# The up half of the MLP moved from float32 products to split high and low products, with up running two steps ahead of down

## What was changed

The chunks of `w_up` are split on the chip: ScalarE copies a chunk to a `float32r` high part in one of three new buffers, and VectorE writes chunk minus high part back over the chunk as the low part. `x1_scaled` is kept as high and low columns side by side (2 x 132). An up step is now 8 products of the high weights with all 264 columns and 8 products of the low weights with the 132 high columns. ScalarE copies the second half of the result out of PSUM, VectorE adds the first half to it, and a second VectorE operation applies ReLU and square. The down half stays in float32. Up runs two steps ahead of down, and the squares of x1 have moved to another place.

```diff
 OUT_CHUNKS = [("w_out", n * P) for n in range(KD)]
-FFN_CHUNKS = [("w_up", 0)] + [c for f in range(NF) for c in ([("w_up", (f + 1) * P)] if f + 1 < NF else []) + [("w_down", f * P)]]
+AHEAD = 2
+FFN_CHUNKS = [("w_up", f * P) for f in range(AHEAD)] + [c for f in range(NF) for c in ([("w_up", (f + AHEAD) * P)] if f + AHEAD < NF else []) + [("w_down", f * P)]]
...
         big = [place(f"weights{n}", A0 + n * 1024, 1024) for n in range(NBIG)]
+        late_low = [place(f"late_low{n}", A2 + 10350 + n * 1024, 1024, F32R) for n in range(2)]
+        big_low = [place(f"weights_low{n}", A0 + n * 1024, 1024, F32R) for n in range(NBIG)]
...
-        xg2 = view(place("x1_scaled", A1 + 1056, KD * OWN), 0, k=KD, t=OWN)
-        x1sq = view(place("x1_squares", A1 + 2112, KD * OWN), 0, k=KD, t=OWN)
+        xg2 = view(place("x1_split", A1 + 1056, 2 * KD * OWN, F32R), 0, k=KD, s=2, t=OWN)
+        y2 = view(place("x_scaled", A1 + 1056, KD * OWN), 0, k=KD, t=OWN)
+        x1sq = view(place("x1_squares", V_AT[1] + 1024, KD * OWN), 0, k=KD, t=OWN)
+        NHIGH = 3
+        high = [place(f"up_high{n}", V_AT[1] + 2080 + n * 1024, 1024, F32R) for n in range(NHIGH)]
...
-        LOW = {"ring": ring_low, "ak": ak_low}
+        LOW = {"ring": ring_low, "ak": ak_low, "big": big_low, "late": late_low}
...
             dve.tensor_tensor(x1[:, j, :], PS[:, 2 + j // 2, j % 2 * OWN:(j % 2 + 1) * OWN], xown[:, j, :], ALU.add).then_inc(on("x1_ready"), 1)
+            for i in [j - 1] * (j > 0) + [j] * (j == KD - 1):
+                dve.wait_ge(on("x_high"), KD - 1 + i + 1)
+                dve.scalar_tensor_tensor(xg2[:, i, 1, :], x1[:, i, :], gffn[:, i:i + 1], xg2.bitcast(F32)[:, i, 0, :],
+                                         ALU.mult, ALU.subtract).then_inc(on("x1_scaled"), 1)
 
         @part("out_slot", "act")
         def _(act, j):
             act.wait_ge(on("x1_ready"), j + 1)
-            act.activation(xg2[:, j, :], x1[:, j, :], ACT.Copy, scale=gffn[:, j:j + 1]).then_inc(on("x1_scaled"), 1)
+            act.activation(xg2[:, j, 0, :], x1[:, j, :], ACT.Copy, scale=gffn[:, j:j + 1]).then_inc(on("x_high"), 1)
...
+        def high_of(f):
+            return high[f % NHIGH]
+
+        @part("up_split", "act")
+        def _(act, f):
+            act.wait_ge(*loaded("w", M_UP[f]))
+            if f >= NHIGH:
+                act.wait_ge(on("up_psum"), f - NHIGH + 1)
+            else:
+                act.wait_ge(on("head_out"), H)
+            act.activation(high_of(f), chunk(M_UP[f]), ACT.Copy).then_inc(on("ring_high"), 1)
+
+        @part("up_split", "dve")
+        def _(dve, f):
+            m = M_UP[f]
+            dve.wait_ge(on("ring_high"), len(SPLIT) + f + 1)
+            dve.tensor_tensor(LOW[SLOT[m][0]][SLOT[m][1]], chunk(m), high_of(f).bitcast(F32), ALU.subtract).then_inc(on("ring_low"), 1)
+
         @part("up", "sync")
         def _(sp, f):
-            for m in (M_UP[f], M_DOWN[f - 1] if f else None):
-                if m is not None and m >= M_OUT + NLATE:
+            for m in [M_UP[f]] + [M_DOWN[f - AHEAD]] * (f >= AHEAD):
+                if m >= M_OUT + NLATE:
                     load(sp, m)
 
         @part("up", "pe")
         def _(pe, f):
             m = M_UP[f]
-            if f < 2:
+            if f >= 2:
+                pe.wait_ge(on("hidden"), 2 * f - 3)
+            else:
                 pe.wait_ge(on("x1_ready"), 2 * f + 2)
-            if f >= 2:
-                pe.wait_ge(on("hidden_relu"), f - 1)
-            pe.wait_ge(*loaded("w", m))
-            w = by_k(chunk(m))
+            pe.wait_ge(on("ring_high"), len(SPLIT) + f + 1)
+            out = PS[:, 2 + f % 2, 0:2 * OWN].rearrange("p (s t) -> p s t", s=2)
+            wh, wl = by_k(high_of(f)), by_k(LOW[SLOT[m][0]][SLOT[m][1]])
             for k in range(KD):
                 if f == 0:
                     pe.wait_ge(on("x1_scaled"), k + 1)
-                mm = pe.matmul(PS[:, 2 + f % 2, 0:OWN], w[:, k], xg2[:, k, :], start=(k == 0), stop=(k == KD - 1))
+                pe.matmul(out, wh[:, k], xg2[:, k, :, :], start=(k == 0), stop=False)
+            pe.wait_ge(on("ring_low"), len(SPLIT) + f + 1)
+            for k in range(KD):
+                mm = pe.matmul(out[:, 0, :], wl[:, k], xg2[:, k, 0, :], start=False, stop=(k == KD - 1))
             mm.then_inc(on("up_psum"), 1)
 
         @part("up", "act")
         def _(act, f):
             act.wait_ge(on("up_psum"), f + 1)
             if f >= 2:
-                act.wait_ge(on("hidden"), f - 1)
-            act.activation(rel[f % 2], PS[:, 2 + f % 2, 0:OWN], ACT.Relu).then_inc(on("hidden_relu"), 1)
+                act.wait_ge(on("hidden"), 2 * f - 3)
+            act.activation(rel[f % 2], PS[:, 2 + f % 2, OWN:2 * OWN], ACT.Copy).then_inc(on("hidden_relu"), 1)
 
         @part("up", "dve")
         def _(dve, f):
             dve.wait_ge(on("hidden_relu"), f + 1)
             if f >= 3:
                 dve.wait_ge(on("down_psum"), f - 2)
-            dve.tensor_tensor(hid[f % 3], rel[f % 2], rel[f % 2], ALU.mult).then_inc(on("hidden"), 1)
+            dve.tensor_tensor(hid[f % 3], PS[:, 2 + f % 2, 0:OWN], rel[f % 2], ALU.add).then_inc(on("hidden"), 1)
+            dve.wait_ge(on("hidden"), 2 * f + 1)
+            dve.scalar_tensor_tensor(hid[f % 3], hid[f % 3], 0.0, hid[f % 3], ALU.max, ALU.mult).then_inc(on("hidden"), 1)
...
-        def _(sp):
-            load(sp, M_DOWN[NF - 1])
+        def _(sp, f):
+            if f >= NF - AHEAD:
+                load(sp, M_DOWN[f])
 
         @part("down", "pe")
         def _(pe, f):
             m = M_DOWN[f]
             pe.wait_ge(*loaded("w", m))
-            pe.wait_ge(on("hidden"), f + 1)
+            pe.wait_ge(on("hidden"), 2 * f + 2)
...
-        TIMELINE += [("up", 0)]
+        TIMELINE += [("up", f) for f in range(AHEAD)]
         for f in range(NF):
-            TIMELINE += [("up", f + 1)] * (f + 1 < NF) + [("down", f)] + [("mlp_factor",)] * (f == 4)
+            TIMELINE += [("up", f + AHEAD)] * (f + AHEAD < NF) + [("down", f)] + [("mlp_factor",)] * (f == 4)
+        first = TIMELINE.index(("out_slot", 0))
+        TIMELINE[first:first] = [("up_split", f) for f in range(NHIGH)]
+        for f in range(NHIGH, NF):
+            TIMELINE.insert(TIMELINE.index(("up", f - NHIGH)) + 1, ("up_split", f))
```

More of the change, by code:

```diff
@@ L1891, in _ @@
                 dve.wait_ge(on("down_psum"), NF + n)
-                y = xg2[:, js, :]
+                y = y2[:, js, :]
                 link(dve, "dve_order", dve.tensor_tensor(y, PS[:, b, 0:w * OWN].rearrange("p (j t) -> p j t", t=OWN),
@@ L2050, in run @@
             for step, *args in TIMELINE:
-                if (step, name) in STEPS and not (step == "down" and name == "sync" and args[0] != NF - 1):
-                    STEPS[step, name](eng, *(() if step == "down" and name == "sync" else args))
+                if (step, name) in STEPS:
+                    STEPS[step, name](eng, *args)
         @block.sync
```

## The program it belongs to

```python
D_MODEL = 1024
D_FF = 4 * D_MODEL
...
    x = x + mix.astype(x.dtype) @ w_out
    u = rmsnorm(x, g_ffn) @ w_up
    x = x + jnp.square(jax.nn.relu(u)) @ w_down
```

## The kernel as it stood

| | |
|---|---|
| time, median of 2 runs | 479.71 us (478.53 to 480.89) |
| profiled execution, span of the slowest core (core 1) | 478.3 us |
| spans of the 8 cores | 466.1 to 478.3 us |
| TensorE busy, share of the span | 441.8 us, 92% |
| VectorE, ScalarE busy | 194.7 us (41%), 127.1 us (27%) |
| share of the chain that ended last: TensorE / lines 1832 (up) and 1866 (down) | 77% / 12% each |
| 400 to 425 us: TensorE, VectorE, ScalarE busy; granted clock; DMA share, GB/s | 25.00, 2.07, 1.97 us; 1.00; 0.86, 294 |
| 450 to 465 us: the same | 15.00, 1.18, 1.12 us; 1.00; 0.00, 1 |
| split of one 128x1024 chunk in the projections: high part on ScalarE (line 538), low part on VectorE (line 543) | 1044 ns, 1219 ns |
| last sum of the output projection on VectorE (line 1795); first record of the first up product | starts at 353.85 us; 353.54 us |

### Profiler output for the unedited kernel

One profiled execution on the slowest core, in us unless ns is written; L12 is line 12 of the kernel. 1 busy time (PEld: TensorE's weight loads), 2 busy tenths in 40 slices (PEclk: granted clock), 3 DMA queues, 4 the chain that ended last, 5 costly groups with the idle time before them and its releaser, 6 DMA issues.

```text
span 478.3 us, 8243 instructions; the slowest of 8 cores (466.1 to 478.3 us)
## 1 busy us (share of the span) xinstructions
PE 441.8 (92%) x3488; PEld 414.5 (87%) x3488; DVE 194.7 (41%) x460; ACT 127.1 (27%) x222; POOL 41.6 (9%) x69
## 2 busy tenths in 40 slices
PE   3799995999999999999897996999999999999994
PEld 3698984999999999989887763778899999999993
DVE  4786499661201582324687245424220100000005
ACT  3852631442211662222401023323020000000012
POOL 0000000200001110002030024331050000000000
PEclk9799996899999999999998996989999999999998
DMA  7948200004000142447232559989289988887001
GB/s 182 321 123 306 33 1 3 1 0 177 1 0 7 44 134 89 137 126 266 53 118 71 172 117 264 293 253 361 87 254 358 352 287 292 294 293 247 1 0 47
DMA packets 25912, 73.72 MB, mean 154 GB/s; under 512 B 5475, under 2 KB 9703, under 8 KB 25236
## 3 DMA queue, kind: packets, MB, share of 16 engines
q1 hardware_dynamic: 25876, 73.20, 47.2%
HBM read 71.26 MB, written 1.92 MB: 153 GB/s over the span
## 4 chain that ended last, share of the span: by engine, by line
PE 77%; DVE 11%; DMA 8%; ACT 1%; issue 1%; POOL 1%; SPq 1%; DVEq 0%; POOLq 0%
PE PS L1832 12%; PE PS L1866 12%; PE PS L399 8%; PE PS L400 8%; PE PS L401 8%; PE PS L461 5%; DMA bias_of_own_pairs<-bias_by_dist 4%; PE PS L1626 4%; PE PS L1772 3%; PE PS L1601 2%; DMA x_raw<-in_x 2%; DVE hgrn_scores L1385 2%; DVE conv_k L718 1%; PE PS L639 1%; DMA bias_head<-bias_of_own_pairs 1%; DVE wv_low L619 1%
## 5 line engine op out<-in xcount | busy, mean ns | idle before, releaser
L399 PE MATMUL PS<-wv_high,x_low 128*128 128x384 f32 (+1 forms) x168 | 56.1, 334 | 3.2 <-DVE gate_f L500 2.2
L400 PE MATMUL PS<-wv_low,x_high 128*128 128x384 f32 (+1 forms) x168 | 54.6, 325 | 0.0
L401 PE MATMUL PS<-wv_high,x_high 128*128 128x384 f32 (+1 forms) x168 | 54.6, 325 | 0.0
L1847 DVE TENSOR_TENSOR hidden<-hidden_relu 128x132 f32<-128x132 f32 x32 | 9.5, 296 | 99.7 <-ACT hidden_relu L1840 99.7
L1832 PE MATMUL PS<-x_scaled,weights 128*128 128x132 f32 x400 | 48.9, 276 | 0.0
L1832 PEld LDWEIGHTS PS<-x_scaled,weights 128*128 128x128 f32 x400 | 46.9, 190 | 0.0
L461 PE MATMUL PS<-x_own,ring 128*128 128x132 f32 (+1 forms) x320 | 41.3, 284 | 5.1 <-DVE keys L513 2.7
L400 PE MATMUL PS<-x_low,ring_high 128*128 128x342 f32 (+1 forms) x144 | 46.0, 319 | 0.0
L401 PE MATMUL PS<-x_high,ring_high 128*128 128x342 f32 (+1 forms) x144 | 46.0, 319 | 0.0
L1866 PE MATMUL PS<-hidden,weights 128*128 128x132 f32 x368 | 45.2, 276 | 0.0
L461 PEld LDWEIGHTS PS<-x_own,ring 128*128 128x128 f32 x320 | 39.2, 196 | 6.0 <-DVE out_gates L524 2.8
(11 more groups left out here) (389 smaller groups left out, 728.1 us busy)
## 6 DMA issues: line engine op xcount, KB each, us to landing
weights<-in_w SPq DMA_DIRECT2D x56, 512.0 KB, 5.7
ring<-in_w SPq DMA_DIRECT2D x30, 512.0 KB, 4.2
x_raw<-in_x SPq DMA_DIRECT2D x8, 514.0 KB, 9.6
late_slot<-in_w SPq DMA_DIRECT2D x8, 512.0 KB, 5.4
bias_head<-bias_by_distance SPq DMA_DIRECT2D x8, 448.0 KB, 5.5
wv_raw<-in_wv SPq DMA_DIRECT2D x2, 1536.0 KB, 10.5
ak_slot<-in_w SPq DMA_DIRECT2D x4, 512.0 KB, 6.3
cache_keys_T<-in_cache_k_T SPq DMA_DIRECT2D x1, 1792.0 KB, 7.5
```

The lines of the kernel that those rows point to most:

```text
L399: pe.matmul(out, ll, rh, start=(n == 0), stop=False)
L400: pe.matmul(out, lh, rl_, start=False, stop=False)
L401: mm = pe.matmul(out, lh, rh, start=False, stop=(n == len(terms) - 1))
```

## Timing with the edit

Slower: a run takes 0.67% more time than it did.

The kernel takes 483.46 us (median) after the change and 480.24 us before it in the same comparison: a ratio of 1.0067, 95% interval 1.0052 to 1.0081. It got slower by 3.2 us, 0.7%.

The account below looks back on a forecast made before the run. The prediction took TensorE to bound the MLP stage, with weights ahead. It summed 479.7 us + 2 (32 longer up steps) + 1 (one wait for x1) = 482.7, said 482 us, range 474 to 488.

Parts of the forecast that it names:

- the handover: From output projection to MLP: first up step needs x1's eighth slice 0.7 us earlier, gets it 0.5 later, waits about 1 us.
- The bound: MLP stage: TensorE sets the time, its records filling every window at clock 1.00; weights arrive ahead, no traffic from 450 us.
- The narrow products: Up step: eight 132-column products go at the pace of their 128-column weight loads, 0.110 us each, 0.88 us together.
- halved arithmetic: Up step, 132-column products: their halved arithmetic goes to waste, as each product already waited as long for its weights.
- The length of a load: Up step: loading 128 weight columns takes about 107 ns, from recorded loads of 188 ns (128 columns) and 84 ns (4).
- The size of the step: Up step: 0.98 + 0.88 = 1.86 us, 0.06 us more than before, about 2 us over 32 steps.
- three splits that VectorE does first: Start of the MLP stage: VectorE first does three low parts, 3.7 us, before sum and low part of each x1 slice.
- Off the path: MLP stage: a chunk's split, 1.04 us on ScalarE and 1.22 on VectorE per 3.6 us step pair, is covered by two steps' lead.
- The other side: Up step: narrow products go by columns at 0.06 us, step 1.46 us, saving 11 us: 469 us; faster by over 2%: chance 0.15.

## Review

### Why the prediction was right

It said 482 us (its sum 482.7), about the same, and that is what came: 483.46 us, 3.2 us slower, against a forecast of 2 to 3. Its mechanism held too, with one step that came out by a little luck (the handover, below).

- **The bound.** It took TensorE as the limit of the MLP stage, with weights ahead. That held: TensorE was busy in the whole window from 400 to 425 us, before and after, at a granted clock of 1.00, and the weights' traffic was over before 450 us.
- **The narrow products (the low weights with 132 columns) wait for their weights. This is the main cause of the outcome.** By its columns alone a narrow product of the rounded type (`float32r`) would take 0.06 us (products of this type with 132 moving columns and only 4 columns of weights started 0.060 us apart, in the kernel before). But the step keeps its 16 loads of 128x128 weights (before, two records with a load each for every float32 product), and each float32 record already stood at the pace of its load. The up step took 1.80 us before and 1.87 after. With 64 weight columns in the narrow products instead of 128 and the moving columns unchanged, eight of them fell from 0.90 to 0.56 us; with 66 moving columns instead of 132 and full loads they stayed at 0.90 us; with 264 they took 0.98 us. So the load sets it, up to somewhere between 132 and 264 columns. The same holds for the kernel before: its float32 up products on half of the columns made the kernel's last 121.86 us only 0.43 us shorter. Cheaper columns could gain nothing there. (By columns alone, 8 x 0.12 + 8 x 0.06 = 1.46 us, the split would have made the up step a fifth shorter; the "halved arithmetic" of the forecast is that of the narrow products alone.)
- **The length of a load.** The forecast took 107 ns for 128 columns, from two recorded loads, and 0.110 us from one to the next. Full loads start 0.112 us apart wherever they set the pace. (It also read sixteen transposes with 32 moving columns as sixteen full loads; two of them load only 4 columns, but the other fourteen are 0.112 us apart, so the reading holds.) The Trainium skill, "TensorE: Matmul & The Clock Gate", section "LDWEIGHTS (loading the stationary operand)", gives a load's time as its number of columns divided by 1.2, in ns, whatever the rows are: 107 ns for 128. The traces agree roughly: 0.112 us from one full load to the next, and recorded loads of 84, 135 and 188 to 192 ns for 4, 64 and 128 columns, that is 0.83 to 0.89 ns for each further column.
- **The size of the step.** It estimated 0.06 us more in each up step; it was 0.070, or 2.25 us over 32 steps. The time is lost in the eight wide products (the high weights with 264 columns): they go at 0.12 us, since their columns are slightly longer than a load, and take 0.97 us where eight float32 records took 0.90. The eight narrow ones take 0.90 us and so give nothing back.
- **The handover.** It expected one wait of about 1 us in the first up step, as the eighth slice of x1 is needed 0.7 us earlier (eight wide products of 0.12 us cover less time than 16 float32 records did) and is ready 0.5 us later (it has a third operation to go through). It was 1.09 us: that step took 2.96 us, the next one 1.87. Counted from the start of the first up step, the slice was ready at 1.34 us before and at 1.90 us after, 0.56 us later; but before it had 0.23 us to spare. The forecast left this out, and its 0.7 and 0.5 us would add up to 1.2; less the 0.23 they come near the measured wait, so that "about 1 us" was right partly by luck. It also named three splits that VectorE does first, and these have no part in it: with two instead of three this part of the kernel was 0.2 us longer, and VectorE stood idle for TensorE before the last pair of slices in either case (0.39 us with three splits, 0.65 us with two).
- **Off the path.** It took the splits (1.05 us on ScalarE, 1.23 on VectorE for a chunk) as covered. They are: VectorE's busy time in the window from 400 to 425 us rose from 2.07 to 12.71 us and ScalarE's from 1.97 to 8.58, while a down step kept its 1.80 us, and the trace shows no wait of TensorE from the second up step to the last down step. The lead of two steps alone, on the float32 kernel, left an up and a down step together at 3.60 us.
- **The other side.** The way it feared, narrow products at the pace of their columns, 0.06 us, was not taken. It takes shorter loads: with 64 columns of weights the narrow products start 0.062 us apart and an up and a down step take 3.32 us together, 0.35 us less. The weights from memory kept up there too at a clock of 1.00 (312 and 316 GB/s in the windows from 375 to 425 us). On cores 0 to 3 the kernel's last 125.20 us became 9.0 to 9.4 us shorter, in spite of 15 us at a clock of 0.81, so the saving of some 11 us that the forecast feared would have been nearly real.

The sum of the measured parts, 1.09 us of waiting and 2.25 us of longer up steps, 3.34 us on every core, is the measured difference of 3.2 us within its interval (0.0052 to 0.0081 of 480.24 us, 2.5 to 3.9 us).

### What to carry to other kernels

Before making a matrix product cheaper per column, look at what its pace is: with 132 moving columns against 128x128 float32 weights, the load of the weights takes as long as one of the two records of a float32 product, and only shorter or fewer loads help, not cheaper columns. Loads of half the width did help here; fewer loads (fewer products, or the operand with more columns as the moving one) were not tried. A split of one float32 product into a wide and a narrow one keeps the number of loads; from the rates below I expect it to pay only where the moving columns are many more than those of the load, which no run here shows. And put a serial trip over other engines behind enough work: a first step that needs its last input sooner uncovers what the step before the change had hidden.

### What the runs showed of the hardware

- A load of the rounded type takes as long as a load of float32 of the same width: 188 to 192 ns recorded, and 0.11 us apart where at most 132 columns move, in float32 up steps, narrow products and down steps alike. One record instead of two per product saves a load; the load itself is not shorter.
- A moving column costs about twice as much in a float32 record as in a record of the rounded type. In the kernel before, float32 records of 512 and 384 columns (lines 1557 and 1556, at 328 us) started 0.43 and 0.32 us apart, 0.84 ns a column; rounded ones of 264 columns 0.12 us apart, 0.46 ns a column. By that rate a float32 record of 132 columns takes 0.11 us (an estimate), as long as the load of 128 columns: at this width the two are level, and by these rates only a product with more columns than its load can gain from the rounded type.
- In several executions cores 0 to 3 were granted 0.81 of the clock, between the two levels of 1.2 and 2.4 GHz, for 15 us from about 353 to 368 us of each core's span, whatever step a core was in. TensorE had been nearly or fully busy (4.8 to 5.0 us in the window from 350 to 355 us), and the DMA share of the core was near 1; the kernel after had the same load there (4.7 to 5.0 us, DMA share 1.0) at a clock of 1.00. It cost about 1.8 to 2.6 us: a step of 16 products took 2.16 instead of 1.80 us. It came in the profiled execution of three of the six experiments on all four cores (half of the low weights' columns, twice the moving columns, the lead alone in float32), in one on cores 2 and 3 only (half of the moving columns), and not in the profiled executions of the kernel before and after. Cores 4 to 7 had the same 0.81 in the three executions first named for 91 to 107 us, most of the MLP stage. The Trainium skill, "TensorE: Matmul & The Clock Gate", section "Seeing it yourself", tells of a third level of 13/16 of the clock, 0.81, once three cores of a die run dense matmuls, which holds while the load lasts. The granted 0.81 agrees with the level, but on cores 0 to 3 it ended after 15 us under the same load, and in the profiled executions of the kernels before and after all eight cores ran the MLP stage at 1.00. What sets it off in one execution and not in another these runs don't show.
